# An encoder with routed experts: results of eight expert pairs sent out as rows, three weight buffers, new orders at the ends of stages

**Profiler page.** The page is one execution under the profiler, slowest core; times in us unless marked ns, Lnnn a source line. Parts: engine busy times, 40 slices in busy tenths (PEclk is TensorE's granted clock), DMA queues, the critical chain, the costliest instruction groups (busy, mean ns, idle before and its releaser), DMA issues.

```text
span 1252.2 us, 16158 instructions
## 1 busy us (share of the span) xinstructions
PE 1209.2 (97%) x5928; PEld 811.7 (65%) x5928; DVE 544.5 (43%) x915; ACT 418.1 (33%) x878; POOL 285.9 (23%) x320
## 2 busy tenths in 40 slices
PE   7999999999999999999999999999999999999996
PEld 6976777888885334444588777688888843444443
DVE  4456453343453124544463654444343611354445
ACT  3427753221242222222252477423222322222222
POOL 3375730000002222220124647100000032222100
PEclk9999999999999999999999999999999999999998
DMA  9401054333739999999912100333345699999992
GB/s 309 157 34 51 1 185 135 83 101 118 285 126 389 412 426 423 424 423 426 358 41 106 50 2 1 117 102 101 101 151 236 241 401 411 425 422 423 425 422 87
DMA packets 104702, 285.90 MB, mean 228 GB/s; under 512 B 14020, under 2 KB 75972, under 8 KB 93040
## 3 DMA queue, kind: packets, MB, share of 16 engines
q1 hardware_dynamic: 92736, 262.15, 54.3%
q0 software_dynamic: 9568, 17.99, 4.0%
q10 hardware_dynamic: 2320, 4.72, 1.0%
HBM read 290.01 MB, written 16.79 MB: 245 GB/s over the span
## 4 chain that ended last, share of the span: by engine, by line
PE 82%; DMA 8%; DVE 4%; ACT 2%; issue 1%; DVEq 1%; ACTq 1%; POOLq 0%; POOL 0%; SPq 0%
PE bank L1440 76%; DMA arena<-w_gate_up 7%; PE bank L1593 2%; PE bank L1728 1%; DMA ring<-w_in 1%; PE bank L1782 1%; PE bank L1655 1%; DVE small L1196 1%; ACTq L942 1%; DVE w_chunk_low L1062 1%; ACT arena L935 0%; DVEq L1346 0%; DVE arena L1192 0%; ACT w_chunk_high L803 0%; PE bank L1510 0%
## 5 line engine op out<-in xcount | busy, mean ns | idle before, releaser
L1440 PE MATMUL bank<-arena 128*64 128x512 f32 (+5 forms) x1506 | 307.5, 496 | 9.7 <-ACT arena L900 2.4
L1440 PEld LDWEIGHTS bank<-arena 128*64 128x64 f32 (+2 forms) x1506 | 142.4, 151 | 151.3 <-issue 123.3
L1440 PE MATMUL bank<-ring,arena 128*64 128x512 f32 (+1 forms) x736 | 171.7, 595 | 1.9 <-DMA ring<-w_gate_up 1.4
L1440 PEld LDWEIGHTS bank<-ring,arena 128*64 128x64 f32 (+1 forms) x736 | 55.4, 139 | 104.8 <-issue 99.4
L1379 DVE TENSOR_TENSOR arena<-arena,bank 128x256 f32<-128x256 f32 x32 | 13.5, 421 | 212.7 <-ACT arena L994 212.7
L1440 PE MATMUL bank<-hT_gate_low,w_chunk_high 128*128 128x512 f32 x256 | 101.6, 397 | 1.5 <-issue 1.2
L1440 PE MATMUL bank<-hT_gate_high,w_chunk_high 128*128 128x512 f32 x256 | 101.1, 395 | 0.0
L1440 PE MATMUL bank<-hT_gate_high,w_chunk_low 128*128 128x512 f32 x256 | 101.1, 395 | 0.0
L1440 PE MATMUL bank<-y_parts,chosen 128*128 128x512 f32 x384 | 99.2, 403 | 0.3
L1062 DVE TENSOR_TENSOR w_chunk_low<-ring,w_chunk_high 128x3072 fp32r<-128x3072 f32 x14 | 47.0, 3359 | 83.0 <-ACT w_chunk_high L803 83.0
L701 POOL TENSOR_TENSOR arena<-arena,small 128x1024 f32<-128x1024 f32 x32 | 62.9, 1966 | 75.9 <-DVE small L1181 75.6
(11 more groups left out here) (246 smaller groups left out, 2121.5 us busy)
## 6 DMA issues: line engine op xcount, KB each, us to landing
arena<-w_gate_up SPq DMA_DIRECT2D x32, 2048.0 KB, 23.1
ring<-w_gate_up SPq DMA_DIRECT2D x28, 2048.0 KB, 24.0
ring<-w_down SPq DMA_DIRECT2D x16, 2048.0 KB, 20.4
arena<-w_down SPq DMA_DIRECT2D x16, 2048.0 KB, 22.0
ring<-w_in SPq DMA_DIRECT2D x34, 512.0 KB, 6.5
arena<-w_out SPq DMA_DIRECT2D x8, 1024.0 KB, 6.2
arena<-w_gate_up SPq DMA_DIRECT2D x8, 1024.0 KB, 6.9
ring<-w_in SPq DMA_DIRECT2D x4, 1024.0 KB, 12.9
```

Source lines behind the costliest of these rows:

```text
L1440: return pe.matmul(out, lhsT, rhs, start=first, stop=last)
```

**Old kernel.**

| what | value |
|---|---|
| median of 3 runs | 1257.2 us (1255.1 to 1257.89) |
| the profiled execution | 1254.13 us, span 1252.2 us |
| TensorE (PE) busy | 1209.2 us, 97% |
| VectorE, ScalarE, GpSimd busy | 544.5, 418.1, 285.9 us |
| first and second expert stage | about 380 to 627 and 995 to 1241 us |
| HBM read, written | 290.01 MB, 16.79 MB |

**Task.**

```python
def encoder_trunk(x, ...):
    for l in range(2):
        h = rms_norm(x, ln_mix[l])
        x = x + token_mixers(h, ...)          # two attentions, sigmoid gates, w_out
        h = rms_norm(x, ln_ffn[l])
        x = x + hier_moe(h, ...)
    return rms_norm(x, ln_final)

def hier_moe(h, w_gr, b_gr, w_er, b_er, w_gate, w_up, w_down):
    grp = argmax of h @ w_gr + b_gr           # 4 groups
    top_v, top_i = lax.top_k(e_logits of that group, 2)
    gate = grp_w * softmax(top_v)
    ...
    a, u = xblk @ w_gate[e], xblk @ w_up[e]   # 1024 x 256 each
    yb = (silu(a) * u) @ w_down[e]            # 256 x 1024
    out = zeros.at[st].add(yb[dest] * sw)
```

**Patch.** Pairs 0 to 7 are sent out and fetched back as rows (`NS` from 4 to 8), so the combining matmuls serve pairs 8 to 15. The third gate-up buffer is used in turn up to pair 8. The sync engine issues a pair's down weights ahead of its second gate-up half, and that half after the down product of the pair that freed the buffer. Half of the first pair's rows are built before the last ranks are known (`early_rows`), and the last combination takes pair 14's half first. At the entry, `x` is loaded first, the gain is one row spread by TensorE, fewer warming matmuls run, and GpSimd splits one of four parts of the first weights instead of two. At the end GpSimd normalizes chunk 0, and chunk 3 is normalized and stored in halves. In the merges, gate banks and product banks change places.

```diff
-NS = 4
+NS = 8
...
-        WARM = (3, 9, 1)
-        ENTRY_WARM = (8, 1, 4)
+        WARM = (3, 2, 1)
+        POOL_FROM = 6
+        ENTRY_WARM = (1, 1, 4)
         GATE_UP_AT = [(1, 0, 2)[r % 3] if r <= NS else r % 2 for r in range(PAIRS)]
...
                             load_gate_up(GATE_UP_AFTER[r], 0)
-                            sp.wait_ge(gate_up_ps, seen * (2 * PAIRS) + (2 * r + 4))
-                            sp.nop(nofuse=True)
-                            load_gate_up(GATE_UP_AFTER[r], 1)
                         if r + 2 < PAIRS:
                             sp.wait_ge(y_ps, seen * (4 * PAIRS) + (4 * r + 8))
                             sp.nop(nofuse=True)
                             load_down(r + 2)
+                        if r in GATE_UP_AFTER:
+                            load_gate_up(GATE_UP_AFTER[r], 1)
...
+                    if l == L - 1:
+                        pool.wait_ge(gain_in, l * 16 + 32)
+                        pool.wait_ge(first_rstd, seen + 1)
+                        pool.nop(nofuse=True)
+                        pool.tensor_scalar(htok_flat[:, 0, :], x[:, 0, :], rstd[:, 0:1], None, ALU.mult)
+                        pool.drain()
+                        pool.tensor_tensor(htok_flat[:, 0, :], htok_flat[:, 0, :], gain, ALU.mult).then_inc(first_h, 1)
...
-            act.dma_start(gain, gains[0:1, :].broadcast_to([P, D])).then_inc(gain_in, 16)
+            act.dma_start(gain[0:1, :], gains[0:1, :]).then_inc(gain_in, 16)
...
-                        pe.wait_ge(exp_done, l * HEADS + HEADS)
+                        pe.wait_ge(exp_done, l * HEADS + HEADS - 1)
                         gate_product(0, 0)
...
+                def early_rows(seen):
+
+                    pe.wait_ge(layer_done, seen * C + C)
+                    pe.wait_ge(htok_whole, seen + (L - l))
+                    pe.wait_ge(early_ready, seen + (l + 1))
+                    for u in range(2):
+                        first_rows(u, (0, 1))
...
+                def late_rows(seen):
+
+                    pe.wait_ge(first_ready, seen + (l + 1))
+                    first_rows(0, (2, 3)).then_inc(xs_ps, 1)
...
+                    first_rows(1, (2, 3)).then_inc(xs_ps, 1)
...
+                    pe.wait_ge(pick_ready, seen * LATE + (2 * (i - G0) + 1))
+                    pe.wait_ge(y_low, seen * (2 * LATE) + (4 * (i - G0) + 2))
+                    for at in range(4):
+                        if at < 2:
+                            pe.wait_ge(combine_done, seen * UNITS + (done + at - 1))
+                        add(at, 0)
+                    pe.wait_ge(pick_ready, seen * LATE + (2 * (i - G0) + 2))
+                    for at in range(4):
...
+                        add(at, 1).then_inc(combine_ps, 1)
+                    for at in range(4, 8):
+                        pe.wait_ge(combine_done, seen * UNITS + (done + at - 3))
+                        add(at, 0)
+                        add(at, 1).then_inc(combine_ps, 1)
...
-                    combine(seen, GROUPS - 1, range(8))
+                    last_combine(seen)
```

More of the change, by code:

```diff
@@ L193, in encoder_kernel @@
         end_ffn = Place.at
-        assert end_ffn <= ARENA - T and end_mix <= ARENA, (end_ffn, end_mix)
+        assert end_ffn + 2 * P <= ARENA - T and end_mix <= ARENA, (end_ffn, end_mix)
         assert PARTS[1][2] == RING + bias_at
@@ L407, in encoder_kernel @@
         IN_ORDER = {1: 0, 4: 1, 2: 2, 3: 3}
-        IN0_QUARTERS = slice(0, 2 * (N_KV + P)), slice(2 * (N_KV + P), 4 * (N_KV + P))
+        IN0_QUARTERS = [slice(2 * i * (N_KV + P), 2 * (i + 1) * (N_KV + P)) for i in range(3)]
         MIX, ROOTS = C - 1, 2 * C - 1
@@ L614, in _ @@
             for c in range(C):
-                sp.wait_ge(final_ready, max(c, 1))
-                sp.nop(nofuse=True)
                 y = (y_prompt, y_sample)[c // 2]
-                sp.dma_start(y[0, (c % 2) * P:(c % 2 + 1) * P, :], htok_flat[:, c, :]).then_inc(result_out, 16)
-            sp.wait_ge(result_out, 16 * C)
+                for u in range(2 if c == C - 1 else 1):
+                    if c == 0:
+                        sp.wait_ge(first_h, sp.snap(passes_before) + 1)
+                    else:
+                        sp.wait_ge(final_ready, c + u)
+                    sp.nop(nofuse=True)
+                    cols = slice(u * 512, (u + 1) * 512) if c == C - 1 else slice(0, D)
+                    sp.dma_start(y[0, (c % 2) * P:(c % 2 + 1) * P, cols], htok_flat[:, c, cols]).then_inc(result_out, 16)
+            sp.wait_ge(result_out, 16 * (C + 1))
             sp.nop(nofuse=True)
@@ L633, in _ @@
                 w = in_parts[0]
[L634 to L639, removed]
+                for k in range(0 if l > 0 else POOL_FROM, KD, 2):
+                    if k in (0, 4, POOL_FROM):
+                        pool.wait_ge(in0_late if k >= 4 else in_in[0], l * 32 + 32)
+                        pool.nop(nofuse=True)
                     both = slice(k * (N_KV + P), (k + 2) * (N_KV + P))
@@ L719, in _ @@
                 pool.tensor_copy(tri_ones, cst[:, P:3 * P]).then_inc(tri_ones_ready, 1)
+                pool.wait_ge(out_ps, l * 8 + 8)
+                pool.nop(nofuse=True)
+                for b in range(2):
+                    pool.memset(xrows[:, b, :], 0.0)
+                pool.drain()
                 pool.wait_ge(excess_ready, l + 1)
@@ L726, in _ @@
                 pool.nop(nofuse=True)
-                with pool.Fori(0, n_pass):
+                with pool.Fori(0, n_pass) as q:
                     seen = pool.snap(passes_before)
[L729 to L733, removed]
                     pool.wait_ge(table_done, seen + 1)
@@ L791, in _ @@
                                 fetch_back(j)
-                    pool.reg_add(passes_before, passes_before, 1)
+                    if l == L - 1:
+                        pool.wait_ge(gain_in, l * 16 + 32)
+                        pool.wait_ge(first_rstd, seen + 1)
+                        pool.nop(nofuse=True)
+                        pool.tensor_scalar(htok_flat[:, 0, :], x[:, 0, :], rstd[:, 0:1], None, ALU.mult)
+                        pool.drain()
+                        pool.tensor_tensor(htok_flat[:, 0, :], htok_flat[:, 0, :], gain, ALU.mult).then_inc(first_h, 1)
+                    pool.reg_add(passes_before, passes_before, 1)
+                    with pool.If(q + 1 < n_pass):
+                        pool.wait_ge(xs_ps, pool.snap(passes_before) * (2 * PAIRS))
+                        pool.nop(nofuse=True)
+                        for b in range(2):
+                            pool.memset(xrows[:, b, :], 0.0)
+                        pool.drain()
         @block.scalar
@@ L832, in _ @@
                     act.wait_ge(in_in[0], 32)
-                    for quarter in IN0_QUARTERS:
+                    for quarter in IN0_QUARTERS[:2]:
                         act.activation(in_parts[0].flat_high[:, quarter], in_parts[0].flat[:, quarter], ACT.Copy).then_inc(w_in0_high, 1)
                     norm_high(0, 0)
+                    act.wait_ge(in0_late, 32)
+                    act.activation(in_parts[0].flat_high[:, IN0_QUARTERS[2]], in_parts[0].flat[:, IN0_QUARTERS[2]], ACT.Copy).then_inc(w_in0_high, 1)
                 next_root(1)
-                next_root(2)
                 if l > 0:
                     norm_high(l, 0)
+                next_root(2)
                 next_root(3)
@@ L1038, in norm_chunk, with norm_last @@
                 norm_rows(c, h_ready if l < L else final_ready)
+            def norm_last(c):
+                dve.wait_ge(root_done, L * ROOTS + c)
+                dve.reciprocal(rstd[:, c:c + 1], root[:, c:c + 1])
+                dve.drain()
+                for u in range(2):
+                    cols = slice(u * 512, (u + 1) * 512)
+                    dve.scalar_tensor_tensor(out=htok_flat[:, c, cols], in0=x[:, c, cols], scalar=rstd[:, c:c + 1], in1=gain[:, cols],
+                                             op0=ALU.mult, op1=ALU.mult).then_inc(final_ready, 1)
             def token_evac(l, c):
@@ L1073, in _ @@
                 if l == 0:
-                    dve.wait_ge(gain_in, 16)
+                    dve.wait_ge(gain_ps, 2)
+                    for u in range(2):
+                        dve.tensor_copy(gain[:, u * 512:(u + 1) * 512], bank[6 + u][:, :])
                     dve.wait_ge(first_root, 1)
@@ L1281, in _ @@
                         dve.drain()
+                        if c == C - 1:
+                            dve.wait_ge(early_ranks_ps, l + 1)
+                            dve.scalar_tensor_tensor(out=first_key[:, 0:2], in0=both[:, 0:2, 0:2], scalar=-1000.0,
+                                                     in1=bank[6][:, 0:2 * NE].rearrange("p (c e) -> p c e", c=2)[:, :, 0:2], op0=ALU.mult, op1=ALU.add)
+                            dve.drain()
+                            mark_early()
                         token_logits(l, c - 1)
@@ L1308, in _ @@
```

(105 more changed lines are left out.)

29 lines of the change are left out of this document (22 added, 7 removed).

**Estimate beforehand.** The prediction took weight transfers to bound the expert stages, with TensorE level with them. Its terms, +8 for the stages, -3 entry, -1.5 attention, -2 final norm, summed to about +1.5 us: 1258.5 us, range 1247 to 1266.

**Outcome.** The edit cost 2.0% of the run time.

The changed kernel takes 1282.2 us (1277.0 to 1283.3) against 1256.9: a ratio of 1.0198, 95% interval 1.0177 to 1.0219. It is 25 us slower, and the forecast range ended at 1266.

A forecast was written before the change was run, and what follows sets the result against it.

The forecast's parts named there:

- the sum's 4 us a stage: Expert stages: weights and combination end later, by up to 5.5 us a layer, with 4 taken as likely.
- That weights bind the stage, so that freed TensorE time gives waits: Expert stage: TensorE and transfers run level; removing 14.8 us of combining matmuls a layer removes no weight bytes, giving waits.
- That the extra rows cost 5.8 us of all engines a stage: Expert stage: four more pairs' rows, out and back, add 2.1 MB a layer, 5.8 us of all transfer engines.
- That a third buffer only lengthens the backlog: Expert stage's weight loads: a third gate-up buffer only lengthens the transfer backlog; no separate size given.
- That pair 15's second gate-up half now lands last, with 20 us of work behind it: Expert stage's end: this half lands last instead of pair 15's down weights, with about 20 us of TensorE work behind it.
- the routing overlap, about 3 us a layer: Routing: overlapping it, about 3 us a layer, only meets the same transfers; the sum counts no gain for it.
- That 6.5 us are won at the ends: Outside the expert stages: gains of 3 at the entry, 1.5 in the attention and 2 at the final norm.
- The entry: Kernel's start: changing GpSimd's split, where 2.77 us of the chain falls on GpSimd's queue, wins about 3 us.
- what was forecast for the attention: Attention's last wait: 0.5 to 1 us won a layer, entered in the sum as 1.5 us.
- The last norm: Kernel's end: the final norm in halves, with chunk 0 moved to GpSimd, wins 2 us.
- The rival named in the prediction: Expert stages: extra rows cost nothing, routing's 3 us a layer reach the end, about 1246 us; faster was given 0.33.

**Why the prediction was wrong.**

The main cause: the expert stages were bound by the transfer of weights as closely as by TensorE, and the change loaded that path in three ways. What it took off TensorE turned into waits, and after the longer waits TensorE's matmuls ran slowly. With eight pairs sent as rows and nothing else, the kernel before went from 1255.7 to 1268.9 us; with three gate-up buffers in turn as well, to 1276.8; with its load order alone put back, the changed kernel took 1273.2 instead of 1282.2 (ratios to the kernel before of 1.0142 and 1.0198). A fourth cause is the end, where GpSimd's part of the last norm cost 6.3 us of span.

The step that failed is the sum's 4 us a stage for extra rows and new load order together, with the third buffer at nothing and slower matmuls not in it: the stages grew by 11.3 and 13.7 us. In the second one TensorE waited 18.3 us for weights instead of 1.4, and five groups of matmuls took 10.1 us more than groups of their size at a granted clock of 1.00 (12.66, 12.22, 12.15 and 12.22 us for 48 that take 10.52, and 6.62 for 16 that take 3.65). The mean granted clock of that stage was 0.96, before 1.00.

- **That weights bind the stage, so that freed TensorE time gives waits: right.** TensorE's waits for weights in the second stage went from 1.4 us to 16.0 with the rows alone, and to 18.3 in the changed kernel. Sending four pairs instead of eight in the changed kernel brought 64 combining matmuls a layer back and made it faster, 1275.9 us. The Trainium skill's "HBM Reference", under "Specifications (TRN2)", puts a core that streams alone at about 425 GB/s, bounded by its 16 transfer engines; the trace agrees, with 424 GB/s at a share of 1.01 from 1110 to 1200 us before the change.
- **That the extra rows cost 5.8 us of all engines a stage: right, and then discounted.** The software queue's share grew by 10.1 us over two stages, for 4.27 MB where 2 x 2.1 had been reckoned, and the weights' end moved by 4.8 us in the second stage with the rows alone. The sum took 4 us a stage for rows and order together, since the rows might be fewer and the last combination overlaps better. They were not fewer, and the rows alone made the stages 5.0 and 6.3 us longer. That step failed by size. The rows also have to be fetched back, two fetches a pair: in the changed kernel with the old load order VectorE stood 4.5 us for them in one pair, which took 17.0 us instead of 15.4.
- **That a third buffer only lengthens the backlog: wrong, and the main step missed.** The loads land in the order in which they were asked for. With three gate-up buffers but two for down weights, a gate-up load for three pairs ahead stands in front of down weights for two pairs ahead. With rows and three buffers in turn in the kernel before, TensorE then waits for down weights in pairs 4 to 9 of the second stage. The waits come to 16.1 us, no more than the 16.0 for all weights with the rows alone, but they are longer, up to 5.1 us instead of 2.0, and the matmuls after them ran slowly: 8.1 us lost against 1.7. That difference of 6.4 us, read from the rows and not tried by itself, is as much as the 6.3 by which the stage grew; in the median the third buffer cost 7.9. The Trainium skill's "DMA: Bandwidth & Descriptors", under "Queues, rings and completion order", says that an engine takes a ring's descriptors in order. The trace agrees: in the changed kernel loads asked for at 1063.89, 1064.26, 1067.30 and 1076.36 us landed at 1086.0, 1091.9, 1097.3 and 1103.3, with the engines at 1.01 of their time from 1076 to 1103.
- **That pair 15's second gate-up half now lands last, with 20 us of work behind it: right, but it cost no wait.** It landed at 1244.6 us, and TensorE, late by then, came to it at about 1245.6. What the new order did change is the stage's start: pair 3's second half is asked for at 402.57 instead of by 396.4 us, and the transfer engines' share falls from 0.99 and 1.01 to 0.76 and 0.78 for 20 us, 4.6 us of idle time. With the old order for this one load the first stage was as short as with the whole old order, 266.7 and 267.9 us against 271.5; the second stage was 0.6 us shorter with the one load and 6.1 with the whole order. The whole order is worth about 7 us by the medians; how much of it lies where stays open.
- **That the routing overlap, about 3 us a layer, only meets the same transfers: right in effect.** Pair 0's gate-up product ended 22.1 us after the start of each stage, against 26.3 and 26.1 before. But then TensorE waited 1.8 us in each stage for pair 1's rows, fetched by the software queue, and the next 48 matmuls took 12.32 and 12.66 us instead of 10.52. Pair 1's down product began 0.8 and 1.0 us later after the stage's start than before.
- **That 6.5 us are won at the ends: wrong in sum.** The entry won nothing (the transposes that follow layer 1's first projections start at 84.89 us, before at 84.65): the wait for GpSimd's half of the weights is gone, but chunk 1's transposes were moved behind the first product, and TensorE waits for chunk 1's split rows instead, until 23.57 us. The stretches ahead of the stages won 0.9 and 1.7 us, about what was forecast for the attention; in all five profiles with these edits they are shorter (up to 368.8 and 352.9 us) than in the three without (from 369.6 and 353.9 us). The last norm was forecast at 2 us won and lost 5.3: GpSimd needed 8.05 us for its chunk in two operations (2.86 and 2.49 us and the gaps), where VectorE needs 1.28 in one, and since chunk 0 is stored first, all stores waited for it. Back on VectorE, the end fell from 14.0 to 7.7 us.

The rival named in the prediction, that the rows slip in free and the routing's 3 us reach the end, was the wrong one. The missing one was a rise in cost: three changes on one saturated queue, each of which delays the bytes needed next.

What stays open: the shares overlap. Rows and three buffers in turn cost 21 us on the kernel before, but taking both out of the changed one gave only 6. What was left in it, the new load order, the early rows and the new last combination, still made the stages 9.6 and 9.9 us longer than before, and was not tried alone.

**What to carry to other kernels.**

When the transfer engines are at 1.0 of their time through a stage, price every change in bytes and in the order of the bytes. Here added traffic counted in full on the kernel before, a load asked for 6 us late left the engines idle for 4.6 us, and a deeper buffer of one operand pushed back another that was needed sooner. The matmuls taken from TensorE there showed no gain. Look at the longest waits and at the granted clock beside them, and not only at the waits' sum: with the same 16 us of waits, a few long ones went with a second stage 6 us longer than many short ones. And before moving work to an idle engine at the very end, look at what waits for it first: here five stores stood behind the slowest chunk.

**What the runs showed of the hardware.**

TensorE's matmuls can be slow after a wait for weights: after 2.00 us of idle time 16 of them took 3.65 us, after 3.56 us the same 16 took 6.62. Timeline of the changed kernel, and the two stretches (granted clock, DMA share, GB/s at the end):

```profile
1136.12 3.65 PE L1492 MATMUL bank<-ring,arena 128*64 128x512 f32 x16 [2.00 <-DMA ring<-w_down]
...
1152.03 6.62 PE L1492 MATMUL bank<-arena 128*64 128x512 f32 x16 [3.56 <-issue]
```

```profile
1130.00:1140.00 10.00, 7.63 (x40) 3.01 (x38) 3.81 (x8) 2.75 (x8) 2.89 (x3) 1.00 1.00 425
1150.00:1160.00 10.00, 7.97 (x24) 2.69 (x26) 1.32 (x2) 1.37 (x2) 1.00 (x1) 0.66 1.00 417
```

The granted clock was 1.00, the level of 2.4 GHz, in the first and 0.66 on average in the second, where part of the time it must have been at the level of 1.2 GHz; the matmuls are slower by 1.8. The length of the wait alone does not tell: in the kernel before with eight pairs sent, 16 such matmuls took 5.35 us after a wait of 1.98. The wait of 3.6 us cost 6.5 here, and a busy share read off such a stretch flatters the kernel: TensorE counts as busy while it runs at the lower level.
